# Two row normalisations moved from VectorE to ScalarE in a hybrid decoder step

### Which function is being tuned?

```python
def layernorm(x, g, b):
    mu = jnp.mean(xf, axis=-1, keepdims=True)
    var = jnp.mean(jnp.square(xf - mu), axis=-1, keepdims=True)
    y = (xf - mu) * lax.rsqrt(var + EPS)
    return (y * g + b)
...
u = jax.nn.gelu(za_u)
v = layernorm(jax.nn.gelu(za_v), a_ln_g, a_ln_b)      # 512 wide, the gate's v rows
ya = u * spatial_fn(v, ws_tril, a_bias)
glu = zb_a * jax.nn.sigmoid(zb_g)
yb = causal_dwconv(concat([hist_b, glu]), b_conv_w) + b_conv_b   # 31 taps, 256 wide
yb = jax.nn.silu(layernorm(yb, b_ln_g, b_ln_b))       # the conv's rows
yc = zc_b * causal_dwconv(concat([hist_c, zc_c * zc_x]), c_conv_w)
y = concat([ya, yb, yc]) @ w_out
...
x = x + y
x = x + square(relu(rmsnorm(x) @ w_ff1)) @ w_ff2
```

### What does the change do?

The subtract-and-multiply of both normalisations becomes one ScalarE activation per tile, Identity(scale * x + bias), with scale the inverse root and bias minus mean times inverse root, each by row. GpSimd makes the bias in two more small operations behind the inverse root. On ScalarE the gate's rows come after the second activation of u and before the squares of the next group's norm; the conv's rows come between places K and C1. On VectorE three conv taps of the next group, which stood between the conv's statistics and its normalisation, are no longer put there and follow with the later units. In the sample group VectorE still makes the normalised rows that are an output.

```diff
-            def vnorm(m):                                   # VectorE
-                for tt in range(nt(m)):
...
-                        dve.wait_ge(S.o_vr, m + 1)
...
-                    dve.tensor_scalar(out=vn[:, tt, :], in0=gv[:, tt, :], scalar1=vst[:, tt, 6:7], scalar2=vst[:, tt, 9:10],
-                                      op0=ALU.subtract, op1=ALU.mult).then_inc(S.d_vn, 1)
+            def vnorm(m):                                   # ScalarE
+                if m > 0:
+                    act.wait_ge(S.hds, 16 * m)
+                act.wait_ge(S.o_vm, 2 * (m + 1))
+                for tt in range(nt(m)):
+                    act.activation(out=vn[:, tt, :], in_=gv[:, tt, :], func=AF.Identity, scale=vst[:, tt, 9:10], bias=vst[:, tt, 10:11]
+                                   ).then_inc(S.a_vn, 1)
...
-            def ynorm(m):                                   # VectorE
-                dve.wait_ge(S.o_yr, m + 1)
-                dve.wait_ge(S.d_cx, m + 1)
-                for tt in range(nt(m)):
-                    dve.tensor_scalar(out=yt[:, tt, :], in0=ps[7][:, tt * 256:(tt + 1) * 256], scalar1=yst[:, tt, 6:7],
-                                      scalar2=yst[:, tt, 9:10], op0=ALU.subtract, op1=ALU.mult).then_inc(S.d_yt, 1)
+            def ynorm(m):                                   # ScalarE
+                act.wait_ge(S.o_ym, 2 * (m + 1))
+                act.wait_ge(S.d_cx, m + 1)
+                for tt in range(nt(m)):
+                    act.activation(out=yt[:, tt, :], in_=ps[7][:, tt * 256:(tt + 1) * 256], func=AF.Identity, scale=yst[:, tt, 9:10],
+                                   bias=yst[:, tt, 10:11]).then_inc(S.a_yt, 1)
...
                 au(m, 1)                                    # ScalarE's order
+                vnorm(m)
                 if m + 1 < NM:
                     n1s(m + 1)
...
                 units(units_at(m, "K"))
+                ynorm(m)
                 units(units_at(m, "C1"))
                 c2(m)
...
                 ystat(m)                                    # VectorE's order
-                if m + 1 < NM:
-                    some_taps(m + 1, 3)
-                ynorm(m)
                 units(units_at(m, "C1"), nx)
...
                 pool.tensor_tensor(out=yst[:, 0:n, 9], in0=yst[:, 0:n, 8], in1=mhalf[:, 0:n], op=ALU.pow).then_inc(S.o_yr, 1)
+                pool.wait_ge(S.o_yr, m + 1)                 # GpSimd, ypow; vpow gets the same
+                pool.tensor_tensor(out=yst[:, 0:n, 10], in0=yst[:, 0:n, 6], in1=yst[:, 0:n, 9], op=ALU.mult).then_inc(S.o_ym, 1)
+                pool.wait_ge(S.o_ym, 2 * m + 1)
+                pool.tensor_scalar(out=yst[:, 0:n, 10], in0=yst[:, 0:n, 10], scalar1=-1.0, scalar2=None, op0=ALU.mult).then_inc(S.o_ym, 1)
```

More of the change, by code:

```diff
@@ L294, in build_nc @@
         nst = sb("nst", [128, 2, 3, 2], F32)
-        vst = sb("vst", [128, 2, 10], F32)
-        yst = sb("yst", [128, 2, 10], F32)
+        vst = sb("vst", [128, 2, 11], F32)
+        yst = sb("yst", [128, 2, 11], F32)
         fst = sb("fst", [128, 2, 3], F32)
@@ L421, in build_nc @@
         S.o_vr = sem("o_vr")
-        S.d_vn = sem("d_vn")
+        S.o_vm = sem("o_vm")
+        S.a_vn = sem("a_vn")
         S.d_vo = sem("d_vo")
@@ L429, in build_nc @@
         S.o_yr = sem("o_yr")
-        S.d_yt = sem("d_yt")
+        S.o_ym = sem("o_ym")
+        S.a_yt = sem("a_yt")
         S.p_yb = sem("p_yb")
@@ L733, in spatial @@
             def spatial(m):
-                pe.wait_ge(S.d_vn, TI(m + 1))
+                pe.wait_ge(S.a_vn, TI(m + 1))
                 if m == 0:
@@ L775, in n2 @@
                 pe.wait_ge(S.d_wo, 2 * TI(m + 1))
-                pe.wait_ge(S.d_yt, TI(m + 1))
+                pe.wait_ge(S.a_yt, TI(m + 1))
                 if m + 1 < NM:
@@ L1058, in av @@
                 if m > 0:
-                    act.wait_ge(S.d_vn, TI(m))
+                    act.wait_ge(S.a_vn, TI(m))
                 if m == 9:
@@ L1317, in vstat @@
                 dve.wait_ge(S.a_gv, v + 1)
+                dve.wait_ge(S.a_vn, TI(m))
                 dve.bn_stats(out=vst[:, tt, 0:6], in_=gv[:, tt, :]).then_inc(S.d_vs, 1)
@@ L1348, in convc, with vnorm_out @@
                         ins.then_inc(S.d_cc, 1)
-            def vnorm(m):
-                for tt in range(nt(m)):
-                    v = TI(m) + tt
-                    if tt == 0:
-                        dve.wait_ge(S.o_vr, m + 1)
-                        if m > 0:
-                            dve.wait_ge(S.hds, 16 * m)
-                    dve.tensor_scalar(out=vn[:, tt, :], in0=gv[:, tt, :], scalar1=vst[:, tt, 6:7], scalar2=vst[:, tt, 9:10],
-                                      op0=ALU.subtract, op1=ALU.mult).then_inc(S.d_vn, 1)
+            def vnorm_out(m):
                 if isamp(m):
+                    dve.wait_ge(S.o_vr, m + 1)
                     l = ly(m)
@@ L1407, in ystat @@
                 dve.wait_ge(S.p_ct, TI(m + 1))
+                dve.wait_ge(S.a_yt, TI(m))
                 for tt in range(nt(m)):
@@ L1503, in vector_engine @@
                 units(units_at(m, "A7"), m)
-                vnorm(m)
+                vnorm_out(m)
                 units(units_at(m, "A8"), m)
@@ L1571, in vpow @@
                 pool.tensor_tensor(out=vst[:, 0:n, 9], in0=vst[:, 0:n, 8], in1=mhalf[:, 0:n], op=ALU.pow).then_inc(S.o_vr, 1)
+                pool.wait_ge(S.o_vr, m + 1)
+                pool.tensor_tensor(out=vst[:, 0:n, 10], in0=vst[:, 0:n, 6], in1=vst[:, 0:n, 9], op=ALU.mult).then_inc(S.o_vm, 1)
+                pool.wait_ge(S.o_vm, 2 * m + 1)
+                pool.tensor_scalar(out=vst[:, 0:n, 10], in0=vst[:, 0:n, 10], scalar1=-1.0, scalar2=None, op0=ALU.mult).then_inc(S.o_vm, 1)
             def ypow(m):
```

### What did one profiled run look like?

One profiled execution on the slowest core, in us unless ns is written; L12 is line 12 of the kernel. 1 busy time (PEld: TensorE's weight loads), 2 busy tenths in 40 slices (PEclk: granted clock), 3 DMA queues, 4 the chain that ended last, 5 costly groups with the idle time before them and its releaser, 6 DMA issues.

```text
span 1625.6 us, 29679 instructions; the slowest of 8 cores (1602.2 to 1625.6 us)
## 1 busy us (share of the span) xinstructions
PE 1460.5 (90%) x9434; PEld 885.5 (54%) x9434; DVE 977.5 (60%) x2124; ACT 629.5 (39%) x1298; POOL 285.7 (18%) x432
## 2 busy tenths in 40 slices
PE   5558876998899999899899999999998999998997
PEld 4426654666555555456556556556555455544554
DVE  3884775777774655666576565677476563642213
ACT  2224433344334424434335335335245244344333
POOL 5202211111211121311111111111112111112111
PEclk8779998999999999999999999999999999999999
DMA  9987999766679748999855589555468756669982
GB/s 169 181 183 102 184 138 211 146 104 138 101 177 190 141 72 144 171 194 236 163 79 123 81 168 229 123 79 121 76 147 217 129 93 83 119 116 231 144 116 83
DMA packets 172121, 231.72 MB, mean 143 GB/s; under 512 B 7262, under 2 KB 141634, under 8 KB 171970
## 3 DMA queue, kind: packets, MB, share of 16 engines
q0 software_dynamic: 135232, 131.09, 58.3%
q1 hardware_dynamic: 36738, 98.73, 19.0%
HBM read 313.87 MB, written 46.99 MB: 222 GB/s over the span
## 4 chain that ended last, share of the span: by engine, by line
PE 69%; DVE 10%; DMA 8%; issue 8%; ACT 3%; POOL 1%; DVEq 0%; ACTq 0%; SPq 0%; POOLq 0%
PE ps L916 24%; PE ps L931 23%; PE ps L667 10%; PE ps L848 7%; DMA hd<-uv 4%; DVE xn L1265 3%; PE ps L711 2%; DVE acc L1252 2%; DMA h2T<-hd 2%; DMA Win<-w_in 1%; PE ps L763 1%; DMA gb<-norm_g 1%; DVE XF L1452 1%; ACT L1093 1%; DVE ps L1400 1%
## 5 line engine op out<-in xcount | busy, mean ns | idle before, releaser
L916 PE MATMUL ps<-h2T,W 128*128 128x384 bf16 (+1 forms) x3328 | 516.6, 311 | 35.9 <-DMA h2T<-hd 25.6
L931 PE MATMUL ps<-W,aT 128*128 128x512 bf16 x2176 | 498.8, 383 | 27.1 <-DVE XF L1452 25.9
L916 PEld LDWEIGHTS ps<-h2T,W 128*128 128x128 bf16 x3328 | 326.8, 100 | 195.9 <-issue 51.0
L1252 DVE SCALAR_TENSOR_TENSOR acc<-G,cA,acc 128x256 f32<-128x256 f32 x960 | 399.9, 477 | 0.7 <-issue 0.3
L1452 DVE TENSOR_TENSOR XF<-ps,XF 128x512 f32<-128x512 f32 x272 | 187.2, 689 | 311.7 <-PE ps L931 311.4
L931 PEld LDWEIGHTS ps<-W,aT 128*128 128x128 bf16 x2176 | 212.1, 99 | 271.8 <-issue 42.7
L1140 ACT ACTIVATE rlt<-ps 128x384 bf16<-128x384 f32 (+1 forms) x416 | 186.8, 450 | 384.7 <-PE ps L916 383.1
L1559 POOL DMA_DIRECT2D W<-w_ff x224 | 170.3, 764 | 834.3 <-PE ps L931 449.9
L667 PE MATMUL ps<-hT,Win 128*128 128x256 bf16 (+1 forms) x2016 | 236.4, 272 | 10.3 <-DMA Win<-w_in 5.4
L667 PEld LDWEIGHTS ps<-hT,Win 128*128 128x128 bf16 x2016 | 191.9, 100 | 52.9 <-issue 15.5
L1155 ACT ACTIVATE aT<-rlt 128x384 bf16<-128x384 bf16 (+1 forms) x416 | 194.9, 475 | 0.0
(11 more groups left out here) (119 smaller groups left out, 701.2 us busy)
## 6 DMA issues: line engine op xcount, KB each, us to landing
W<-w_ff POOLq DMA_DIRECT2D x224, 512.0 KB, 9.8
XF<-xm SPq DMA_DIRECT2D x34, 512.0 KB, 12.0
xm<-XM SPq DMA_DIRECT2D x16, 1024.0 KB, 5.1
xf<-XF SPq DMA_DIRECT2D x17, 512.0 KB, 15.1
y<-XF SPq DMA_DIRECT2D x17, 512.0 KB, 4.4
XM<-xin SPq DMA_DIRECT2D x8, 1024.0 KB, 10.3
hd<-uv SPq DMA_DIRECT2D x16, 512.0 KB, 10.5
XM<-xf SPq DMA_DIRECT2D x8, 1024.0 KB, 11.3
```

The costliest lines, as they stand in the source:

```text
L916: ins = pe.matmul(ps[u % 2][:, 0:n], lhsT=W[uh][:, c, hc % 4 * 128:(hc % 4 + 1) * 128], rhs=h2T[:, t0:t0 + n_t, c, :], start=(c == 0), sto ...
L931: ins = pe.matmul(ps[2 + u % 2][:], lhsT=aT[:, c, t * 128:(t + 1) * 128], rhs=W[2 + half][:, c, :], start=(c == 0), stop=(c == 7))
L1252: ins = dve.scalar_tensor_tensor(out=dst, in0=src, scalar=bcw(l, k, c), in1=dst, op0=ALU.mult, op1=ALU.add)
```

### What were the times without the change?

| | |
|---|---|
| time, median of 3 runs | 1624.57 us (1619.6 to 1624.67) |
| the profiled execution: its own time, and span of its slowest core | 1627.2 us, 1625.6 us |
| TensorE busy | 1460.5 us (90%) |
| VectorE busy | 977.5 us (60%) |
| ScalarE busy | 629.5 us (39%) |
| GpSimd busy | 285.7 us (18%) |
| chain that ended last, by engine | TensorE 69%, VectorE 10%, DMA 8%, issue 8%, ScalarE 3%, GpSimd 1% |
| the gate's normalisation, VectorE, 34 times | 17.2 us, 545 ns each |
| the conv's normalisation, VectorE, 34 times | 16.9 us, 536 ns each |
| inverse roots for both, GpSimd, 18 times each | 14.0 us and 12.7 us |
| granted TensorE clock, by core | 0.963 to 0.969 of full speed |

### What did the forecast say?

TensorE was taken to bound the kernel (busy 90% of the span). Losses of 13 and 5 us less 11 us gained made about 7 us slower: 1631 us, range 1615 to 1643 us.

### What happened to the run time?

Change in run time: +1.1%.

| | before | after |
|---|---|---|
| time, median of all runs | 1622.09 us (6 runs beside the change) | 1641.22 us (6 runs) |
| ratio, with 95% interval | | 1.0107 (1.0076 to 1.0139) |
| the profiled execution: its own time, span of its slowest core | 1627.2, 1625.6 us | 1633.73, 1631.8 us |
| VectorE busy | 977.5 us | 949.0 us |
| ScalarE busy | 629.5 us | 668.7 us |

Executions in which a whole die ran at a lower clock (two after, one before) are left out of the ratio: the others took 1633.7 to 1642.3 us after and 1619.2 to 1624.7 us before. The change costs 1.07%, about 17 us.

What follows compares the result with a forecast made beforehand.

Steps and rivals of the forecast that it cites:

- 11 us of gain: Gaps between the conv's transposes filled by second products: PSUM drain comes some 1.9 us sooner, about 11 us gained over six groups.
- 13 us of loss: Gaps filled by three or four first products: second transposes move from 930.80 to about 933, 2.2 us lost in each of six.
- The blockade: Until the conv's normalised rows at about 931.0, ScalarE drains no first-product bank, so the third unit starts only at 931.5.
- 5 us for the six other groups: Six more groups pay about 0.8 us each for the longer chain to the conv's normalised rows: 5 us.
- a draw: Gate's rows on ScalarE: the first group gains about 2 us, and delays to drains cost about as much later.
- mostly covered: Gate's rows, 1.2 us of ScalarE per group ahead of the next norm's squares: their wait was said to be mostly covered.
- strongest counter-case: Drains catch up inside later units and freeing VectorE pays in full: about 1614 us; faster by over 0.3% had chance 0.27.

### Why was the prediction right, and where its sizes were off?

Between the conv's two transposes each group has a gap, filled by a few units of the MLP: first products, which ScalarE's relu drains from two PSUM banks, or second products, which VectorE drains. The main cause of the loss is ScalarE's program order there. The conv's normalisation was put on ScalarE ahead of the relus that empty the two banks of the first MLP product, and there ScalarE waits for a bias that VectorE and GpSimd are still making. TensorE runs two units, fills both banks and stands still for 2.3 to 3.0 us, and in 29 of the 48 cases (six groups, eight cores) a lower clock was granted behind the stop. With the conv's part alone the kernel took 1.0132 of the time before; with the whole change but the conv's rows behind those relus it took 1.0042; with the conv's rows on ScalarE only in the six groups where no relu waits there it took 0.9959. TensorE's waits for a relu were 9.2 us before, 28.9 us after (16.2 of them between the transposes, where before had none) and 11.4 us with the order exchanged.

Point by point:

- The prediction was 1631 us for 1624.57, 0.4% slower; measured were 1.07%, between 0.76% and 1.39%. The direction and the mechanism of the main loss held, the size was too small. At 1641.2 us the kernel lies just inside the forecast range (1615 to 1643 us): the width of the range covered terms that were missing.
- It counted 11 us of gain in six groups whose gap is filled by second products, because VectorE's drain no longer stands behind the normalisation. Measured: 49.0 us fell to 37.8 us, 11.2 us. Some luck is in the agreement: 10.0 us of it is idle time, and 1.2 us is a clock that no longer fell, which the forecast did not have.
- It counted 13 us of loss in six groups filled by first products, 2.2 us each. Measured: 29.2 us rose to 46.5 us, 17.3 us. This is the term that was mis-sized. The blockade itself came as told: TensorE's idle time rose by 13.5 us, and in the group that the forecast was worked out on, the third unit was forecast 5.1 us after the first transposes and started 5.4 us after them. What was put at nothing is the clock, the other 3.8 us. In that group, on the slowest core, the granted clock after 3.03 us of idle was 0.50, and the unit behind it took 2.72 us where it takes 1.46 us at full clock; 1.26 us lost again, and the second transposes took 0.87 us instead of 0.60 us. The Trainium skill, page "TensorE: Matmul & The Clock Gate", Part 1, gives 1.2 GHz as the effective clock of the idle array; the granted clock of 0.50 agrees, though not every stop here brought it. The trace of the kernel before already held the price: a unit of 3.36 us instead of 1.89 us behind 1.97 us of idle.
- Smaller errors in the same term cancel in part. ScalarE's two passes took 1.02 us, not 0.78: the price was taken from a relu, which has no scale and bias by row. GpSimd's two operations took 0.26 us each in that group, not 0.36.
- It counted 5 us for the six other groups. Measured: 3.7 us.
- It had no term for what follows. From the second transposes to the output projection the groups lost 3.1 us more (91.9 to 95.0 us); in the same group of the slowest core the clock is still 0.61 in the first half microsecond of that stretch. That the clock explains all of it was not tested.
- It took the gate's rows as a draw, a gain of 2 us in the first group against delays to drains. That failed. The first spatial matmuls waited 6.9 us for VectorE's rows and wait 3.8 us for ScalarE's, but the gain does not last: the way from the first group's v matmuls to its conv's first transposes took 31.2 us before and 30.9 us after, since TensorE then waits 3.9 us instead of 1.8 us for the next norm's rows, whose squares stand behind the gate's passes on ScalarE (means of the cores). And the delays were more: with the gate's rows alone on ScalarE the kernel took 1.0068 (1.0042 to 1.0094), and TensorE's waits for a relu rose by 4.4 us. Put behind the next norm's squares and the relus after them instead, the same work made the kernel faster, 0.9967. The step that failed is the draw itself, the delays counted as no more than the gain: what mattered was not the wait of the gate's rows ("mostly covered") but what stood behind them, each pass taking 0.80 us and not the 0.60 us that was assumed.
- Its strongest counter-case was that ScalarE's blockade is absorbed inside later units and the kernel comes out at about 1614 us, 0.9935 of the time before. The blockade was not absorbed. With the conv's rows on ScalarE only in the six groups filled by second products, where no relu stands behind them, the kernel took 0.9959 (0.9933 to 0.9985), so a gain of nearly that size is there once the order is out of the way.

What stays open: the two parts alone cost 0.68% and 1.32%, together 1.07%. The intervals allow a plain sum (from 1.17% up, against at most 1.39%), and the full change was not timed in the same set as the parts, so whether they add up cannot be said. The gate's part alone is some 11 us by its ratio, of which the waits for a relu show 4.4 us; where most of the rest goes is not shown. And the kernel with both repairs, the conv's rows on ScalarE in the six groups alone and the gate's rows behind the relus, was not run.

### What carries over to other kernels?

Before moving work to an engine with time to spare, look at what stands behind it in that engine's program order: a wait there is passed on to everything behind it, here to the two banks that feed TensorE, and a busy share of 41% does not show it. The same instruction can gain in one group and lose in the next, so cost it by what fills the gap in each, not by the mean. And a stop of TensorE can cost more than its length, since the clock after it may be granted at half: here behind some stops of 2.0 to 3.0 us, and not behind others of the same length.

### What did the runs show of the hardware?

- An activation with scale and bias by row took longer than one without: 802 ns for 128x512 (the gate's rows, from SBUF) beside 596 ns for a gelu of that size, and 561 ns for 128x256 (the conv's rows) beside 384 ns for a relu. The kernel before has the same price in its Silu with both operands, 560 ns for 128x256. The Trainium skill, page "ScalarE: Activation LUTs", section "What ACT_TABLE_LOAD costs", gives 186 ns and 0.833 ns an element with immediate scale and bias, and about 93 ns more for each operand by row; the estimate by that page for two of them is 0.59 and 0.80 us, and the trace agrees to 5%.
- Identity between gelu and Silu brought no table load: 18, 17 and 1 loads before and after, 1283 ns each. The same page of the Trainium skill, section "Table sets: the hidden batching unit", states that cheap functions such as identity are in every set; the trace agrees.
- A stop of TensorE did not always bring the lower clock: after 3.03 us of idle a unit took 2.72 us on one core, and on another core of the same run, in the same group and after the same 3.03 us, it took the usual 1.46 us. In the kernel before, 12 of the 40 stops of 1.96 to 1.97 us in gaps filled by second products were followed by a lower clock.
